# Own-token units spread anew over the steps, and the rank projection in fp32 column groups

### Which function is being tuned?

```python
h = rms_norm(x, norm_g) * (1 + scale) + shift            # 256 latents, 256 context tokens, D = 2048
(a_q, a_i, a_ff, a_fb, a_g, b_q, b_k, b_v, b_rf, b_rb, b_g, m_a, m_b) = split(einsum('bld,dn->bln', h, w_in))
f_f = lb + (1 - lb) * sigmoid(a_ff)                      # first mixer, keys are 1 - f; f_b alike
o_a = bidirectional_scan(a_q, 1 - f_f, 1 - f_b, a_i, log(f_f), log(f_b))
lf_bf = log_sigmoid(einsum('blr,rk->blk', b_rf, gk_w[0]) + gk_b[0]) / 16     # rank -> decay, b_rb alike
o_b = bidirectional_scan(b_q * 256**-0.5, b_k, b_k, b_v, lf_bf, lf_bb)       # column-major order
y = sigmoid(m_a) * (group_rms_gate(o_a, a_g) @ w_pa) + sigmoid(m_b) * (group_rms_gate(o_b, b_g) @ w_pb)
out = rms_norm(x + gate * (y @ w_out), final_norm_g)
```

### Which lines change?

The 126 units that lie in the steps are spread anew: before, three in each step and four in steps 6 to 11; now three, but two in steps 2 to 7 and five in the weighing steps 21 to 26. The rank projection is done in fp32 on the unsplit weights and the unsplit hidden state, in four column groups that each sum every fourth row tile, in two halves: one behind the first key half, one in the head behind two further units. The four partial sums are added by the matmul with `fold` that also turns the result. The rank weights are loaded at the start instead of with the late constants, and their two splits are gone.

```diff
--- before.py
+++ after.py
@@ -78,28 +78,34 @@
 FIRST_UNIT = {name: M_UNITS.index((name, 0)) for name, _ in GROUPS}
 LAST_UNIT = {name: M_UNITS.index((name, n - 1)) for name, n in GROUPS}
 M_HEAD = FIRST_UNIT["aq"]
-PER_STEP = 3
 K_STEPS = B_TILES + 2 * A_HEADS
-
-LONG_STEPS = range(6, 12)
-STEP_UNITS, _u = [], M_HEAD
-for _k in range(K_STEPS):
-    STEP_UNITS.append(list(range(_u, _u + PER_STEP + (_k in LONG_STEPS))))
-    _u += len(STEP_UNITS[-1])
-REST_UNITS = list(range(_u, len(M_UNITS)))
-
-LEFT = FIRST_UNIT["ai"] - _u
-LEFT_PER_LEVEL = -(-LEFT // (A_LEVELS + 1))
-KEY_HALVES = B_TILES // 2
-
-HALVES_AT = [KT + i for i in (4, 7, 10, 12, 14, 16, 18, 19)]
-KEYS_COME = [KT + i for i in (1, 7, 11, 16)]
 OUT_STEP = 3
 LEV_STEP = OUT_STEP + B_TILES
 UNPERM_STEP = LEV_STEP + B_LEVELS + 2
 G_STEP = UNPERM_STEP + 1
 G_PER_STEP = 3
 G_STEPS = -(-KT // G_PER_STEP)
+
+
+def units_in(k):
+
+    if 2 <= k < B_TILES:
+        return 2
+    return 5 if G_STEP <= k < G_STEP + G_STEPS else 3
+
+
+STEP_UNITS, _u = [], M_HEAD
+for _k in range(K_STEPS):
+    STEP_UNITS.append(list(range(_u, _u + units_in(_k))))
+    _u += len(STEP_UNITS[-1])
+REST_UNITS = list(range(_u, len(M_UNITS)))
+
+LEFT = FIRST_UNIT["ai"] - _u
+LEFT_PER_LEVEL = -(-LEFT // (A_LEVELS + 1))
+KEY_HALVES = B_TILES // 2
+
+HALVES_AT = [KT + i for i in (4, 7, 10, 12, 14, 16, 18, 19)]
+KEYS_COME = [KT + i for i in (1, 7, 11, 16)]
 STREAM, USED_UP = [], []
 for _i in range(M_HEAD):
 
@@ -373,7 +379,7 @@
         region_e = Carve(sb("e_state", [P, 3168]))
         region_e.at = 2 * B_TILES * P + SLOTS
         wr_raw = region_e.take(KT * 2 * RANK)
-        r_raw = wr_raw[0:2 * RANK, :]
+        r_raw = wr_raw
         region_e.at = 0
         bg_s, gate_s, mb_s, ag_s, ma_s, o_t = [region_e.take(CH) for _ in range(6)]
 
@@ -460,7 +466,7 @@
         rstd0_done, xn_done, xT_done, xT_read = sem("rstd0_done"), sem("xn_done"), sem("xT_done"), sem("xT_read")
         mod_ready = sem("mod_ready")
         h32_done, h_hi_done, h_done, own_done = sem("h32_done"), sem("h_hi_done"), sem("h_done"), sem("own_done")
-        wr_hi_done, wr_done = sem("wr_hi_done"), sem("wr_done")
+        wr_here = sem("wr_here")
         m_used, m_read = sem("m_used"), [sem("m_read0"), sem("m_read1")]
         hi_done, lo_done, half_used = sem("hi_done"), sem("lo_done"), sem("half_used")
         rank_done, k_read = sem("rank_done"), sem("k_read")
@@ -562,11 +568,12 @@
             sp.wait_ge(out_saved, 32)
 
 
-        CONSTS, LATE_CONSTS = 4, 7
+        CONSTS, LATE_CONSTS = 4, 6
         @block.gpsimd
         def _(pool):
             for dst, src in ((ident[:, :], ident_d), (lbl, lb_d), (b_col, b_col_d), (g_col, g_col_d)):
                 pool.dma_start(dst, src).then_inc(consts, 16)
+            pool.dma_start(wr_raw, wr_d).then_inc(wr_here, 16)
 
             def own_hidden(part):
 
@@ -577,7 +584,7 @@
             own_hidden(0)
 
             pool.wait_ge(m_used, 2 * KT - RING)
-            for dst, src in ((wr_raw, wr_d), (bgk, bgk_d), (sel, sel_d), (mask_a[:, :], mask_a_d),
+            for dst, src in ((bgk, bgk_d), (sel, sel_d), (mask_a[:, :], mask_a_d),
                              (lm_a[:, :, :], lm_a_d), (perm[:, :, :], perm_d),
                              (row_sel[:, :], row_sel_d)):
                 pool.dma_start(dst, src).then_inc(late_consts, 16)
@@ -585,6 +592,7 @@
             own_hidden(1)
 
             pool.wait_ge(h_done, KT)
+            pool.wait_ge(rank_done, 2)
             pool.drain()
             pool.memset(gk_raw, 0.0).then_inc(gk_zero, 1)
             pool.wait_ge(gk_zero, 1)
@@ -725,10 +733,11 @@
                     turn_quarters(step, {"bqT": 3, "aqT": 4, "obT": 5, "oaT": 6, "yT": 7}[kind], 2 if kind == "bqT" else 4)
                 elif kind == "rankT":
                     pe.wait_ge(rank_read, 1)
+                    pe.wait_ge(fold_here, 16)
                     bank = bank_free(pe, step)
                     for t in range(TILES):
-                        mm = pe.transpose(bank[:, t * 2 * RANK:(t + 1) * 2 * RANK], r_raw[:, t * P:(t + 1) * P],
-                                          ident[0:2 * RANK, 0:2 * RANK])
+                        mm = pe.matmul(bank[:, t * 2 * RANK:(t + 1) * 2 * RANK], r_raw[:, t * P:(t + 1) * P],
+                                       fold[:, 0:2 * RANK], start=True, stop=True)
                     mm.then_inc(done_of(step), 1)
                 elif kind == "rankP":
 
@@ -850,6 +859,16 @@
                 mm.then_inc(half_used, 1)
 
 
+            def rank_half(part):
+
+                pe.wait_ge(wr_here, 16)
+                pe.wait_ge(h_hi_done, (part + 1) * KT // 2)
+                for kt in range(part * KT // 2, (part + 1) * KT // 2):
+                    j = kt % 4
+                    mm = pe.matmul(ps["a"][j * 2 * RANK:(j + 1) * 2 * RANK, :], wr_raw[:, kt * 2 * RANK:(kt + 1) * 2 * RANK],
+                                   xT[:, kt, :], start=kt < 4, stop=kt >= KT - 4)
+                mm.then_inc(rank_done, 1)
+
             XT_AT = 8
             for u in range(HALVES_AT[-1] + 1):
                 if u in HALVES_AT:
@@ -859,6 +878,8 @@
                     else:
                         pe.wait_ge(xT_read, KT)
                     key_half(n, ps_k[n % 2][:, :], 0)
+                    if n == 0:
+                        rank_half(0)
                 group_unit(u)
                 for kt in range(2 * (u - XT_AT), 2 * (u - XT_AT) + 2):
                     if 0 <= kt < KT:
@@ -878,20 +899,11 @@
             rest = list(range(HALVES_AT[-1] + 1, M_HEAD))
             for u in rest[:2]:
                 group_unit(u)
-            pe.wait_ge(wr_done, 1)
+            rank_half(1)
+            for u in rest[2:]:
+                group_unit(u)
             pe.wait_ge(late_consts, 16 * LATE_CONSTS)
-
             pe.wait_ge(part_done, B_TILES)
-            for kt in range(KT):
-                pe.wait_ge(h_done, kt + 1)
-                at = slice(kt * 2 * RANK, (kt + 1) * 2 * RANK)
-                pe.matmul(ps_k[1][0:2 * RANK, :], w_hi[1][:, at], h_hi[:, kt, :], start=kt == 0, stop=False)
-                pe.matmul(ps_k[1][0:2 * RANK, :], w_hi[1][:, at], h_lo[:, kt, :], start=False, stop=False)
-                mm = pe.matmul(ps_k[1][0:2 * RANK, :], w_lo[1][:, at], h_hi[:, kt, :], start=False, stop=kt == KT - 1)
-                if kt == KT - 1:
-                    mm.then_inc(rank_done, 1)
-                if kt in (KT - 5, KT - 1):
-                    group_unit(rest[-1 if kt == KT - 1 else -2])
 
             def decays_of(k):
 
@@ -905,16 +917,14 @@
                 first_slot = MID if k >= B_TILES and (k - B_TILES) % 2 == 0 else 0
                 dst = bank[:, 0:SLOTS - first_slot]
 
-                if k == 1:
-                    pe.wait_ge(rank_read, 1)
-                elif 2 <= k < B_TILES + 2:
+                if 2 <= k < B_TILES + 2:
                     pe.wait_ge(bk_read, k - 1)
                 elif k >= B_TILES + 2:
                     pe.wait_ge(k_read, k - B_TILES - 1)
                 if k < B_TILES:
                     key_half(B_TILES + k, dst, 1)
                     for n, u in enumerate(STEP_UNITS[k]):
-                        if n == 2:
+                        if n == len(STEP_UNITS[k]) - 1:
                             decays_of(k)
                         group_unit(u)
                 else:
@@ -974,8 +984,6 @@
 
                 k, half = divmod(n, 2)
                 w = arrived(act, ("K", k))
-                if n == B_TILES + 1:
-                    act.wait_ge(rank_done, 1)
                 if n >= 2:
                     act.wait_ge(half_used, n - 1)
                 act.activation(w_hi[half][:, :], w[:, half * (UNIT // 2):(half + 1) * (UNIT // 2)],
@@ -1016,6 +1024,8 @@
 
             def keys_part(n):
                 act.wait_ge(half_used, n + 1)
+                if n == 0:
+                    act.wait_ge(rank_done, 1)
                 act.activation(k_part[n], ps_k[n % 2][:, :], ACT.Copy).then_inc(part_done, 1)
 
             for part in range(2):
@@ -1049,12 +1059,11 @@
                                 split_hi(n + 2)
                     keys_part(B_TILES - 1)
             act.wait_ge(late_consts, 16 * LATE_CONSTS)
-            act.activation(w_hi[1][:, 0:KT * 2 * RANK], wr_raw, ACT.Copy).then_inc(wr_hi_done, 1)
             split_hi(B_TILES)
 
-            act.wait_ge(rank_done, 1)
+            act.wait_ge(rank_done, 2)
             for to, at in SIDE_BY_SIDE:
-                mm = act.activation(r_raw[:, to], ps_k[1][0:2 * RANK, at], ACT.Copy)
+                mm = act.activation(r_raw[:, to], ps["a"][:, at], ACT.Copy)
             mm.then_inc(rank_read, 1)
             split_hi(B_TILES + 1)
             bank = group_filled(act, "bq")
@@ -1306,16 +1315,13 @@
                 if part == 0:
                     for n in range(PARTS_EARLY + 1):
                         split_lo(n + 1)
-            dve.wait_ge(wr_hi_done, 1)
             dve.wait_ge(late_consts, 16 * LATE_CONSTS)
```

(18 more changed lines are left out.)

### Where does the old version spend its time?

How to read it: one execution, slowest core, us unless ns; L and a number is a source line. 1 busy time by engine, 2 the same in 40 slices (tenths; PEclk the granted TensorE clock), 3 DMA queues, 4 the chain that set the end, 5 groups by cost and what they waited for, 6 DMA issues and landing times.

```text
span 905.5 us, 15194 instructions; the slowest of 8 cores (894.6 to 905.5 us)
## 1 busy us (share of the span) xinstructions
PE 798.8 (88%) x5465; PEld 523.0 (58%) x5465; DVE 408.8 (45%) x945; ACT 257.7 (28%) x417; POOL 57.3 (6%) x64
## 2 busy tenths in 40 slices
PE   1465899998989989999999999999999996999755
PEld 0031466554646667677767777676777773777210
DVE  1204115225656667888554455344556546332000
ACT  2226115216655722212123222212332212111100
POOL 1000010202111110000000000000000022400000
PEclk9997999998998999999999999999999998999885
DMA  8999999999899999999998686799999899999995
GB/s 257 332 337 335 323 325 333 279 312 330 251 323 330 317 322 316 297 308 310 333 288 311 204 290 215 269 324 321 316 340 333 290 322 322 282 342 342 340 321 211
DMA packets 39208, 277.41 MB, mean 306 GB/s; under 512 B 4752, under 2 KB 5088, under 8 KB 5856
## 3 DMA queue, kind: packets, MB, share of 16 engines
q1 hardware_dynamic: 37152, 268.71, 89.5%
q10 hardware_dynamic: 720, 4.21, 1.4%
q0 software_dynamic: 1264, 3.53, 1.3%
HBM read 276.17 MB, written 0.26 MB: 305 GB/s over the span
## 4 chain that ended last, share of the span: by engine, by line
PE 66%; DMA 23%; DVE 4%; ACT 3%; issue 2%; DVEq 1%; ACTq 1%; SPq 1%; POOL 0%; POOLq 0%
DMA raw<-weights 18%; PE bank L845 13%; PE bank L674 13%; PE bank L848 12%; PE bank L847 12%; DMA raw_late<-weights 4%; PE bank L709 2%; PE bank L651 2%; PE bank L699 2%; PE bank L694 2%; PE bank L718 2%; PE bank L695 1%; DMA cols<-cond_cols 1%; PE bank L819 1%; PE bank L659 1%
## 5 line engine op out<-in xcount | busy, mean ns | idle before, releaser
L845 PE MATMUL bank<-h_hi,w_hi 128*128 128x512 f32 (+1 forms) x640 | 246.4, 385 | 1.6 <-DVE w_lo L1241 1.5
L847 PE MATMUL bank<-h_lo,w_hi 128*128 128x512 f32 (+1 forms) x640 | 237.6, 371 | 0.0
L848 PE MATMUL bank<-h_hi,w_lo 128*128 128x512 f32 (+1 forms) x640 | 237.5, 371 | 0.0
L1241 DVE TENSOR_TENSOR w_lo<-raw,w_hi 128x1024 fp32r<-128x1024 f32 x76 | 92.2, 1224 | 198.9 <-ACT w_hi L981 198.5
L981 ACT ACTIVATE w_hi<-raw 128x1024 fp32r<-128x1024 f32 x76 | 79.8, 1057 | 312.2 <-DMA raw<-weights 215.6
L845 PEld LDWEIGHTS bank<-h_hi,w_hi 128*128 128x128 f32 x640 | 122.1, 191 | 54.4 <-issue 40.3
L848 PEld LDWEIGHTS bank<-h_hi,w_lo 128*128 128x128 f32 x640 | 121.3, 189 | 16.3
L847 PEld LDWEIGHTS bank<-h_lo,w_hi 128*128 128x128 f32 x640 | 121.8, 190 | 14.1
L674 PE MATMUL bank<-raw,small 128*32 128x512 f32 x256 | 43.8, 770 | 53.3 <-DMA raw<-weights 41.8
L674 PE MATMUL bank<-raw,h_own 128*32 128x512 f32 x616 | 77.9, 606 | 6.9 <-DMA raw<-weights 6.9
L674 PEld LDWEIGHTS bank<-raw,small 128*32 128x32 f32 x256 | 6.6, 120 | 79.2 <-issue 79.1
(11 more groups left out here) (265 smaller groups left out, 912.2 us busy)
## 6 DMA issues: line engine op xcount, KB each, us to landing
raw<-weights SPq DMA_DIRECT2D x211, 1024.0 KB, 10.9
b_state<-weights SPq DMA_DIRECT2D x21, 1024.0 KB, 11.3
raw_late<-weights SPq DMA_DIRECT2D x18, 1024.0 KB, 15.3
a_state<-weights SPq DMA_DIRECT2D x6, 1024.0 KB, 14.0
xs<-tokens ACTq DMA_DIRECT2D x4, 1024.0 KB, 23.7
e_state<-rows POOLq DMA_DIRECT2D x5, 256.0 KB, 8.5
e_state<-level_masks_b POOLq DMA_DIRECT2D x1, 448.0 KB, 9.3
b_state<-decay_weights POOLq DMA_DIRECT2D x6, 64.0 KB, 9.3
```

What stands on the lines that cost most here:

```text
L845: pe.matmul(dst, hi, h_hi[:, kt, first_slot:SLOTS], start=n < 2 * B_TILES and i == 0 or kt == 0, stop=False)
L847: pe.matmul(dst, hi, h_lo[:, kt, first_slot:SLOTS], start=False, stop=False)
L848: mm = pe.matmul(dst, lo, h_hi[:, kt, first_slot:SLOTS], start=False, stop=n < 2 * B_TILES and i == KT // 2 - 1 or kt == KT - 1)
L1241: dve.tensor_tensor(w_lo[half][:, :], raw[slot][:, half * (UNIT // 2):(half + 1) * (UNIT // 2)], w_hi[half][:, :].bitcast(F32), ALU.subtra ...
```

### What were the times without the change?

| what | value |
|---|---|
| median of 3 runs | 909.46 us (900.65 to 911.5) |
| profiled execution | 907.3 us |
| span of its slowest core (core 7) | 905.5 us |
| TensorE busy | 798.8 us, 88% |
| VectorE, ScalarE, GpSimd busy | 45%, 28%, 6% |
| weight queue, share of the 16 DMA engines | 89.5%, 268.71 MB |

### What was expected?

Which of TensorE and the transfers binds was taken to change by stage: transfers early, TensorE from 500 to 600 us. Gains of 6.9 + 3 + 2 less 3 made 9 us, so 909.5 becomes about 900 us, range 889 to 909.

### Faster or slower?

Run time went up by 0.94%.

The change made the kernel slower: the ratio of the times is 1.0094, 95% interval 1.0056 to 1.0132. The median of all 22 runs of the kernel before was 909.2 us, but these runs lie in two groups, ten from 898.6 to 901.7 us and the others from 909.0 us up, so the second series is the cleaner one: 909.1 us against 899.8 us, ratio 1.0091 (1.0063 to 1.0119).

A forecast was written before the change was run, and what follows sets the result against it.

The forecast's parts named there:

- the weighing steps could get bound by transfers: Weighing steps, six transfers each: later steps start with an empty ring, five losing 3 us, giving 915; no separate chance.
- 6.9 us of waits for weights come back: Between 180 and 350 us: TensorE's idle time waiting for weights, 6.9 us, can be given back by moving units out.
- 3 us for VectorE: Early steps: score-matmul waits for VectorE, 6.1 us, stay; shorter steps hide less of the chain of decays, 3 us lost.
- 3 us of clock come back: Early stretch: the clock falls beside gaps, 0.89 in two windows of 30 us; 3 us of that expected back.
- the early stretch is bound by transfers and the weighing steps have gaps of them: Transfers saturated to about 230 us and around 260 to 350; share 0.71 and 0.79 from 500 to 600 us.
- moving units leaves TensorE's own time alone: Moving 12 units from steps 2 to 11 into the weighing steps moves hardly any TensorE time, but some 12 MB.
- 2 us of the rank projection's saving reach the end: Rank projection: 48 matmuls, 11 us, become 4 in fp32; of 7 us saved, 2 count, as TensorE waits at 193 us.
- the end moves with the steps: End of the kernel, reached through transfers of raw_late: they were taken to start earlier by the same amount.

The follow-up runs named there:

- the second series: The changed kernel once more with no edit, beside the same runs of the kernel before: 909.1 us against 899.8 us, ratio 1.0091.
- the three kernels made from it: Changed kernel with 12 transfers cut to an eighth, with 8 units moved instead of 12, or with the key tile earlier: ratios to before 1.0002, 1.0007, 1.0017.

### Why was the prediction wrong?

The forecast was 900 us, 9 us faster, with 889 to 909 us as its range; the kernel became 0.9% slower, which is 8 to 9 us.

The main cause is that 12 units, moved from steps 2 to 11 into the weighing steps 21 to 26, cost more there than they gave back where they left. With the new spread alone, steps 2 to 12 became 10.4 us shorter, hardly what 12 units take TensorE (12 x 0.93 = 11.2 us, from three units in 2.78 us), and steps 21 to 27 became 22.3 us longer, twice that. The whole took 917.3 us against 905.6 us, 1.2% more than before. The excess in the weighing steps is for the most part a wait that was not there. With five units to a step, the next key tile comes last of six transfers in the stream and lands late; ScalarE stands at its split and makes the copies of the turned hidden state only afterwards; in the changed kernel TensorE waits for those 9.3 us per core (1.5 us before). With the key tile placed ahead of the last two units in the stream, and nothing else changed, these waits fell to 0.8 us, the stretch from 124.5 to 118.3 us, and the time from 909.1 to 902.1 us. That part is the order of the stream. In its place came 3.1 us of waits for the units' own transfers, which I take for the rate of the transfers.

The changed kernel adds up like this, by an estimate from means over the cores: up to step 21 it gains 12.7 us (450.8 against 463.5 us, in traces from runs of like speed), of which 11.2 us are the matmuls that moved, so 1.5 us net; steps 21 to 27 then take 19.7 us more, which is 8.5 us beyond those matmuls. That makes 7.0 us lost, and the runs beside each other on one chip give 6.4 us (901.5 against 895.1 us). The time is that of the slowest core and lost more, 9.3 us, since the wait differs by core: steps 21 to 27 took 121.7 to 129.4 us on the eight cores where all took 104.4 to 105.4 us before. With the key tile earlier the weighing steps still take 2.4 us beyond the moved matmuls, a little more than the early steps win, and the kernel is as fast as before and no faster (902.1 against 899.8 us, ratio 1.0017, 0.9992 to 1.0043).

The Trainium skill, page "Perfetto Trace Analysis", section "Tensor Engine Instruction (MATMUL, LD_WEIGHTS)", calls ScalarE, VectorE and GpSimd strict FIFO. The trace agrees: the hidden state was turned by 464.2 us, and its 0.60 us copy ran only at 467.45 us, behind a split that had waited 16.1 us for its transfer and started at 464.42 us, and behind one other copy.

Point by point:

- *That the weighing steps could get bound by transfers, 15 us and 915 us, kept as the strongest rival and not as a term*: this is the step that failed most. The sum put the price of the moved units in the weighing steps, beyond their matmuls, at nothing, although over 35 us of transfers were to go into room for 25 us. Measured, it was 8.5 us beyond the units' matmuls in the changed kernel and 11.1 us with the spread alone. The rival's mechanism was told too simply as well: TensorE waited not for its units but, through ScalarE, for the next key tile. And the later steps did not lose: step 27 takes 14.3 us on most cores of the traces in the tables and 15.7 us at most.
- *That 6.9 us of waits for weights come back, less 3 us for VectorE*: this step failed too. The waits for weights did vanish between steps 2 and 12 (5.3 us per core to none), but the waits for VectorE, nearly all in the score matmuls, grew from 6.1 to 11.3 us with the spread alone. I had counted 3 us for it, and it took 5.2 us, all that had been won. I read it so: the chain of the decays was nearly as long as the steps, and with fewer units to cover it, it set the pace; no run shows this by shortening the chain.
- *That 3 us of clock come back*: not with the spread alone, and for the most part in the changed kernel. The clock lost 5.8 us in steps 2 to 12 before, 6.0 us with the spread alone and 5.9 us with the rank change alone, as the sum over time of the missing share of the granted clock; it lost 3.3 us in the changed kernel and 3.5 to 3.9 us in the three kernels made from it that also have two units in steps 2 to 7. So some 2 us came back where both parts of the change were in; why it needs both stays open.
- *That the early stretch is bound by transfers and the weighing steps have gaps of them*: right in the main, and the moved transfers did close the gaps (from 500 to 600 us the DMA share was 0.73 to 0.77 on the eight cores before and 0.90 to 0.95 after). But between steps 2 and 12 TensorE waited as much for VectorE (6.1 us) as for transfers (5.3 us).
- *That moving units leaves TensorE's own time alone*: right. Of the 22.3 us that the spread alone adds to the weighing steps, 11.2 us are the units' matmuls, 9.1 us more waits for ScalarE, and the remaining 2 us are within the 3.5 us that the clock, at 1.00 before, now loses there.
- *That 2 us of the rank projection's saving reach the end*: small and still too much. Done alone, the projection let step 0 start 4.9 us earlier and step 2 0.7 us later, and the ratio is 1.0002. On one core TensorE, ahead of the stream, waited 4.3 us for the split of the first key tile, ran at the lower level (0.63 instead of 0.39 us a matmul, a granted clock of 0.51, 1.2 against 2.4 GHz) for some 5 us, and then waited for transfers as before. Together with the spread it may be worth 2 us: step 21 starts at 450.8 us with both and at 452.8 us with the spread alone, on one chip. They are probably the 2 us of the clock over again.
- *That the end moves with the steps*: right. From step 27 to the end all kernels of the tables take 330 to 332 us.

What stays open is how far the decays' chain alone bounds steps 2 to 7.

### What carries over to other kernels?

Moving work into a stretch with idle transfers has two prices: what hid a dependency chain where the work was, and what the order of the stream does where it goes. When a step gets more transfers, put early in the stream the one that an in-order engine waits for ahead of other duties: that alone took 7 us off here. TensorE's waits for ScalarE were 1.5 us with four transfers to a step, 2.7 us with five and 9.3 to 10.6 us with six, with a ring of five buffers throughout; that the number of buffers is the limit is a guess, as no kernel here changed it. And a wait that disappears from the list is a gain only if the wait next in line doesn't grow by as much.

### What did the runs show of the hardware?

The same kernel before took 905.6 us on one chip and 899.8 us on another, in 25 and 19 runs; each chip has one series, so chip and series are not told apart. A stretch without waits for transfers is alike on both (163.2 to 163.6 us from step 27 to step 39, with no wait of TensorE for weights), and the head, where transfers are saturated, is not: with the same program up to there, step 2 starts at 193.1 to 194.7 us in three traces on the one and at 189.0 and 191.3 us in two on the other. Traces of two kernels from different chips can differ by some 5 us before the change is counted.
